# Three low parts of output weight chunks moved from VectorE to GpSimd in a hybrid decoder layer

## The chip, the cores and the metric

One core of a Trainium2 chip runs the kernel. The metric is the device time of one execution in microseconds. Engines are named as the profile names them: PE is TensorE, PEld its weight loads, DVE is VectorE, ACT is ScalarE, POOL is GpSimd, SP is SyncE, whose queue starts most transfers.

## The reference, cut to what matters

512 tokens of width 1024 go through one decoder layer. The normed input is multiplied by a wide `w_in`; one branch is sliding-window attention, the other gated linear attention. Their results are projected by `w_attn_branch` and `w_gla_branch`, gated and added, multiplied by `w_out`, and added to the stream; a mixture of experts follows.

```python
y_attn = swa_with_sinks(qa, ka, va, attn_sinks) @ w_attn_branch
y_gla = og.reshape(B, T, GLA_V_W) @ w_gla_branch
merged = jax.nn.sigmoid(gate_a) * y_attn + jax.nn.sigmoid(gate_g) * y_gla
h = h + (merged @ w_out) * valid[None, :, None]
xn2 = rms_norm(h, norm2_w).reshape(B * T, D)
```

## The kernel before

**Split products.** Each float32 product up to `w_out` is computed as three products of parts: high x high, high x low and low x high. The high part of a weight chunk is the chunk rounded to fp32r by ScalarE (line 1251, `whi`); the low part is the chunk minus its high part, by VectorE (line 1567, `wlo`). Both are 128 x 2048 elements for the chunks that matter here.

**Chunks and buffers.** The weights come in 26 chunks of 1 MB (the first is small). Chunks 18 and 20 are the two halves of `w_gla_branch`, 19 and 21 those of `w_attn_branch`, and 22 to 25 the four column quarters of `w_out`; `WO` is 22. There are two raw buffers: chunk c is loaded into `wraw[c % 2]`. SyncE waits, before it issues the load of chunk c, until the low part of chunk c - 2 is made (line 1141), in one queue in order. Chunks up to 21 share two pairs of high and low buffers; chunks 22 and 23 have pairs of their own, and 24 and 25 take the pairs of 20 and 21, so their high parts wait until the last unit of those chunks is multiplied (line 1244).

**The order.** One list, `SCHEDULE`, is written out by hand; every engine walks through it and does its part of each step. `("prep", c)` is both parts of a chunk, `("hi", c)` and `("lo", c)` one alone. `("unit", c, u)` is one product of chunk c: for chunks 18 to 21, 12 matmuls of 512 columns into a PSUM bank, for 22 to 25, 24 matmuls of 256 columns for one block of 128 tokens. Units take banks 0, 1 and 2 in turn, so TensorE can start a unit only when the unit three back has been evicted. The part of the list in question is

```python
s += [("prep", 21), ("unit", 20, 0), ("prep", 22), ("unit", 20, 1), ("unit", 20, 2), ("prep", 23), ("unit", 20, 3), ("hi", 24)]
s += [("unit", 21, u) for u in range(4)] + [("lo", 24), ("hi", 25)]
```

**Evictions.** VectorE evicts a unit of chunks 18 to 21 by multiplying the bank into the gate (line 1633). For chunks 19 and 21 it then adds the two branches (line 1637, both inputs in SBUF), ScalarE makes the high part of the sum (line 1297, `mhi`), and VectorE the low part (line 1639, `mlo`, both inputs in SBUF). A unit of the output chunks is added from its bank to `h` (line 1642).

**The first outputs.** Units (22, 0) and (23, 0) are multiplied together in 48 matmuls (`first_outputs`, lines 674 to 679) that wait for `mhi` and `mlo` slice by slice. Behind them come the transposes of `h` (line 916) and unit (24, 0), which needs the low part of chunk 24.

**GpSimd.** It makes reciprocal roots, rotary positions and the output norm of linear attention (all by one helper, line 1952) until about 170 us, then small copies; from 290 us it has nothing to do but one-column operations, until it gathers rows for the experts.

Of the kernel before, what the change touches and what calls it, by code (L numbers as in the profile page):

```python
# [16 lines left out]
F32 = mybir.dt.float32  # L17
# [4 lines left out]
ALU = mybir.AluOpType  # L22
# [47 lines left out]
WO = 22  # L70
# [121 lines left out]
def schedule():  # L192

    s = [("xin",), ("prep", 0), ("xT",), ("prep", 1), ("xm", 0)]
    s += [("unit", 0, 0), ("unit", 1, 0), ("xm", 1), ("prep", 2), ("unit", 1, 1), ("unit", 0, "m"), ("gates", 0)]
    s += [("prep", 3), ("unit", 2, 0), ("gates", 1), ("z",), ("unit", 2, 1), ("unit", 2, "m")]  # L200
    s += [("prep", 4)] + [("unit", 3, 0), ("decay",)] + [("unit", 3, u) for u in (1, 2, 3, "m")]
    s += [("prep", 5)] + [("unit", 4, u) for u in (0, 1, 2, 3, "m")]
    s += [("prep", 6), ("unit", 5, 0), ("kdm",), ("unit", 5, 1), ("kd", 0), ("unit", 5, 2), ("kd", 1), ("unit", 5, 3), ("kd", 2),
          ("unit", 5, "m"), ("krope",)]
    s += [("prep", 7), ("unit", 6, 0), ("kd", 3), ("kv", -1), ("unit", 6, 1), ("kv", 0), ("unit", 6, 2), ("kv", 1), ("unit", 6, 3)]
    s += [("prep", 8)]
    for b in range(NB):
        s += [("unit", 7, b)]
        if b < 3:
            s += [("kv", 2 + b)]  # L210
        if b == 1:
            s += [("qrope", 0)]
    s += [("kv", 5), ("kv", 6), ("qrope", 1)]
    s += [("prep", 9), ("unit", 8, 0), ("attT", 0), ("kT",), ("unit", 8, 1), ("attT", 1), ("qrope", 2)]
    s += [("unit", 9, 0), ("glao", 0), ("qT", 0), ("qrope", 3), ("unit", 8, 2), ("attT", 2)]
    s += [("unit", 9, 1), ("glao", 1), ("qT", 1), ("ognorm", 0), ("unit", 8, 3), ("attT", 3), ("prep", 10)]
    s += [("unit", 9, 2), ("glao", 2), ("ognorm", 1), ("unit", 9, 3), ("qT", 2), ("glao", 3), ("ognorm", 2), ("qT", 3), ("ognorm", 3)]

    pairs = [(b, i) for b in range(NB) for i in range(4)]

    def product(n):
        b, i = pairs[n]
        return [("PV", b, i)] + ([("onorm", b)] if i == 3 else [])

    for c in range(10, 18):
        s += [("prep", c + 1)]
        for u in range(2):
            n = 2 * (c - 10) + u
            b, i = pairs[n]
            s += [("unit", c, u)]  # L230
            if n >= 5 and i == 1:
                s += [("metaT", b - 1), ("S", b, i), ("PT", b, 0)] + product(n - 2)
            else:
                s += (product(n - 2) if n >= 2 else []) + [("S", b, i)]
                s += [("PT",) + pairs[n - 1]] if n >= 1 else [("vmeta",)]
            if i == 2:
                s += [("ogT", b)] + ([("oT", b - 1)] if b >= 1 else [])
            s += [("sig", c, u)]
    s += [("prep", 19), ("unit", 18, 0)] + product(14) + [("PT",) + pairs[15], ("unit", 18, 1), ("metaT", NB - 1)] + product(15)
    s += [("unit", 18, 2), ("oT", NB - 1), ("unit", 18, 3)]  # L240
    s += [("prep", 20)] + [("unit", 19, u) for u in range(4)]
    s += [("prep", 21), ("unit", 20, 0), ("prep", 22), ("unit", 20, 1), ("unit", 20, 2), ("prep", 23), ("unit", 20, 3), ("hi", 24)]
    s += [("unit", 21, u) for u in range(4)] + [("lo", 24), ("hi", 25)]
    for n in range(4 * NB):
        s += [("unit", WO + n % 4, n // 4)] + ([("lo", 25)] if n == 0 else [])
        s += [("hT", n - 1)] if n >= 1 else []
        s += [("rstd", (n - 4) // 4)] if n >= 4 and n % 4 == 0 else []
        s += [("logit", n - 2)] if n >= 2 else []
        s += [("rank", (n - 8) // 4)] if n >= 8 and n % 4 == 0 else []
        s += [("pick", (n - 9) // 4)] if n >= 9 and n % 4 == 1 else []  # L250
        s += [("rowhi", (n - 5) // 4)] if n >= 5 and n % 4 == 1 else []
        s += [("rowlo", (n - 6) // 4)] if n >= 6 and n % 4 == 2 else []
        s += [("route", (n - 5) // 4)] if n >= 5 and n % 4 == 1 else []
        s += [("weigh", (n - 6) // 4)] if n >= 6 and n % 4 == 2 else []
    s += [("rank", 2), ("hT", 15), ("pick", 2), ("rstd", 3), ("logit", 14), ("logit", 15)]
    s += [("select", 0, 0), ("select", 0, 1), ("select", 1, 0), ("rowhi", 3), ("route", 3), ("rank", 3), ("pick", 3), ("rowlo", 3)]
    s += [("select", 1, 1), ("select", 2, 0), ("select", 2, 1), ("select", 3, 0), ("select", 3, 1)]
    return s
# [6 lines left out]
def layer_kernel(nc, x, meta_tokens, norm1_w, w_in, q_norm_w, k_norm_w, attn_sinks, gla_gate_up, gla_gate_bias,  # L265
                 gla_norm_w, w_attn_branch, w_gla_branch, w_out, norm2_w, router_rows, norm2_rows,
                 expert_w_gate, expert_w_up, expert_w_down, table, triangle, rows_hbm, out):
    with ExitStack() as ctx:
# [3 lines left out]
        def sem(name):  # L272
            return ctx.enter_context(nc.semaphore(name))
# [35 lines left out]
        wraw = [at(f"wraw{i}", i * 8 * K1, [P, KT * CW]) for i in range(2)]  # L309
        whi = [at(f"whi{i}", (16 + 8 * i) * K1, [P, KT * CW], F32R) for i in range(2)]  # L310
# [130 lines left out]
        s_w = [sem(f"weights{i}_loaded") for i in range(2)]  # L441
        s_hi = sem("weights_hi")
        s_lo = sem("weights_lo")
        s_half_hi = sem("first_columns_hi")
        s_half_lo = sem("first_columns_lo")
        s_part = sem("first_parts_copied")
# [90 lines left out]
        def w_source(c):  # L537
            kind, c0, n, kt = CHUNKS[c]
            if kind == "wa":
                return w_attn_branch[0, :, c0:c0 + n].rearrange("(k p) n -> p k n", p=P)  # L540
            if kind == "wg":
                return w_gla_branch[0, :, c0:c0 + n].rearrange("(k p) n -> p k n", p=P)
            if kind == "wo":
                return w_out[0, :, c0:c0 + n].rearrange("(k p) n -> p k n", p=P)
            return w_in[0, :, c0:c0 + n].rearrange("(p k) n -> p k n", k=KT)

        def w_view(t, c):
            kind, c0, n, kt = CHUNKS[c]
            return t[:, 0:kt * n].rearrange("p (k n) -> p k n", k=kt)

        def split(t, c, own):
            return own if c == 0 else w_view(t[split_buffer(c)], c)
# [60 lines left out]
        def _(pe):  # L613
# [49 lines left out]
            def first_outputs():  # L663

                pair = []
                for c in (WO, WO + 1):
                    pe.wait_ge(s_lo, c + 1)
                    ps = banks.take(pe, "unit", ("unit", c, 0))
                    pair.append((ps, w_view(whi[split_buffer(c)], c), w_view(wlo[split_buffer(c)], c)))
                for ks in (range(KT - 1), (KT - 1,)):  # L670
                    for ps, wh, wl in pair:
                        for k in ks:
                            pe.wait_ge(s_mhi, k + 1)
                            nc.tensor.matmul(ps[:, 0:CW], mhi[:, 0, k, :], wh[:, k, :], start=(k == 0), stop=False)
                            nc.tensor.matmul(ps[:, 0:CW], mhi[:, 0, k, :], wl[:, k, :], start=False, stop=False)
                    for i, (ps, wh, wl) in enumerate(pair):
                        for k in ks:
                            pe.wait_ge(s_mlo, k + 1)
                            last = nc.tensor.matmul(ps[:, 0:CW], mlo[:, 0, k, :], wh[:, k, :], start=False, stop=(k == KT - 1))
                        if ks[-1] == KT - 1:  # L680
                            last.then_inc(banks.done(("unit", WO + i, 0)), 1)
# [3 lines left out]
            for step in SCHEDULE:  # L685
# [22 lines left out]
                elif kind == "unit":  # L708
# [8 lines left out]
                            first_units()  # L717
                        continue
                    if c == 1 and u == 1 or u == 0:
                        pe.wait_ge(s_lo, c + 1)  # L720
                    if c == 0 and u == "m":
                        pe.wait_ge(s_xlo, 1)
                    wh, wl = split(whi, c, gd_hi), split(wlo, c, gd_lo)
# [414 lines left out]
        def _(sp):  # L1138
            def load_w(c):
                if c >= 2:  # L1140
                    sp.wait_ge(s_lo, c - 1)
                sp.dma_start(w_view(wraw[c % 2], c), w_source(c)).then_inc(s_w[c % 2], 16)


# [63 lines left out]
        def _(act):  # L1208
# [29 lines left out]
            for step in SCHEDULE:  # L1238
# [169 lines left out]
                elif kind == "hT":  # L1408
                    n = step[1]
                    q, b = n % 4, n // 4  # L1410
                    if n in (0, 3):
                        act.wait_ge(s_lo, WO + (3 if n == 0 else 4))
                    if q == 0 and b >= 2:
                        act.wait_ge(*banks.filled(("logits", b - 2)))
                    act.wait_ge(*banks.filled(step))
# [80 lines left out]
        def _(dve):  # L1496
# [58 lines left out]

            for step in SCHEDULE:
                kind = step[0]
                if kind in ("prep", "lo"):
                    c = step[1]
                    wl, raw, wh = split(wlo, c, gd_lo), w_view(wraw[c % 2], c), split(whi, c, gd_hi)  # L1560
                    if c == 1:
# [385 lines left out]
        def _(pool):  # L1947
# [3 lines left out]
            def tt(o, a, b, op=ALU.mult):  # L1951
                return nc.gpsimd.tensor_tensor(o, a, b, op)  # L1952
# [26 lines left out]
            for step in SCHEDULE:  # L1979
# [6 lines left out]
                elif kind == "xm" and step[1] == 0:  # L1986
# [8 lines left out]
                    link(tt(tabm[:, 1, :], C("ssm", NM), qk_w[0:NM, 3, :]))  # L1995
                    tt(tri_r[:, :], k_tok[:, 0, :], k_tok[:, 0, :]).then_inc(s_tri, 1)
                    tt(router[:, :, :], router[:, :, :], norm2_r[:, :].unsqueeze(2).to_broadcast([P, KT, LOGITS])).then_inc(s_router, 1)
                elif kind == "krope":
                    for b in range(NB):
                        pool.wait_ge(*banks.emptied(("unit", 5, b)))  # L2000
# [118 lines left out]
```

## Time and profile before

| | us |
|---|---|
| median of 3 runs | 665.88 (665.67 to 666.65) |
| the profiled execution, its own time | 665.99 |
| its span in the profile | 664.2 |
| TensorE busy | 644.5 |
| VectorE busy | 390.1 |
| ScalarE busy | 214.6 |
| GpSimd busy | 107.8 |

The span is the time between the first and the last instruction that the profiler records; the execution's own time is a little longer. The branch projections of chunks 18 to 21 and the first outputs lie between 284 and 345 us, and the experts fill the time after about 400 us.

### The profile page before, as it was taken

To read this page: it belongs to the slowest core of one execution; us is meant where nothing else is said; L and a number is where in the kernel's file an instruction comes from. 1 tells how busy PE (TensorE), PEld (TensorE's weight loads), DVE (VectorE), ACT (ScalarE), POOL (GpSimd) and SP (SyncE) were. 2 spreads that over 40 slices of the span, in tenths; PEclk is the share of its full clock that TensorE was granted. 3 is DMA by queue.
4 is the path that set the end of the run, shared out by engine and by line. 5 is a ranking of instruction groups with operands and counts; after the bars stand their busy time and mean duration, and the time that the engine had idled before them with its cause. 6 is when DMAs were issued, how large, how long until landed. Compare 5 with 4: busy or idle time off the path is not lost.

```text
span 664.2 us, 10048 instructions
## 1 busy us (share of the span) xinstructions
PE 644.5 (97%) x3887; PEld 459.1 (69%) x3887; DVE 390.1 (59%) x721; ACT 214.6 (32%) x436; POOL 107.8 (16%) x168
## 2 busy tenths in 40 slices
PE   5799999999999999999989999999999999999998
PEld 3579999998787878778789995454444445453535
DVE  4648335688997979776765567444353535261605
ACT  6346222224444343432435475202020111110112
POOL 3300006899400000000000010201010101010010
PEclk9899999999999999999999999999999999999999
DMA  7432222302232211111554076999999999999943
GB/s 246 151 126 65 64 65 77 114 1 64 65 104 81 70 65 63 64 64 64 172 195 174 33 282 241 419 399 423 400 422 395 420 398 420 406 415 406 415 183 126
DMA packets 49793, 138.77 MB, mean 209 GB/s; under 512 B 6202, under 2 KB 28235, under 8 KB 41556
## 3 DMA queue, kind: packets, MB, share of 16 engines
q1 hardware_dynamic: 47298, 134.44, 53.1%
q0 software_dynamic: 2304, 3.64, 1.5%
q8 instruction: 31, 0.51, 0.3%
q14 instruction: 14, 0.11, 0.0%
q10 hardware_dynamic: 146, 0.07, 0.0%
HBM read 138.69 MB, written 4.19 MB: 215 GB/s over the span
## 4 chain that ended last, share of the span: by engine, by line
PE 87%; DVE 6%; ACT 3%; issue 2%; DMA 1%; POOL 0%; ACTq 0%; DVEq 0%
PE bank L1008 16%; PE bank L617 13%; PE bank L618 12%; PE bank L619 12%; PE bank L1022 8%; PE bank L1132 8%; PE bank L859 1%; DVE y_lo L1928 1%; PE bank L1033 1%; PE bank L961 1%; PE bank L892 1%; PE bank L927 1%; ACT whi L1251 1%; DVE sig_a L1637 1%; DVE sig_a L1633 1%
## 5 line engine op out<-in xcount | busy, mean ns | idle before, releaser
L1008 PE MATMUL bank<-w_pair,xgT 128*64 128x512 f32 x512 | 113.8, 596 | 0.0
L1008 PEld LDWEIGHTS bank<-w_pair,xgT 128*64 128x64 f32 x512 | 35.2, 137 | 66.4 <-issue 65.4
L1567 DVE TENSOR_TENSOR wlo<-wraw,whi 128x2048 fp32r<-128x2048 f32 (+1 forms) x25 | 56.4, 2258 | 19.9 <-ACT whi L1251 19.9
L617 PE MATMUL bank<-whi,xhi 128*128 128x256 f32 x224 | 64.4, 287 | 0.0
L619 PE MATMUL bank<-whi,xlo 128*128 128x256 f32 x224 | 62.9, 281 | 0.0
L618 PE MATMUL bank<-wlo,xhi 128*128 128x256 f32 x224 | 62.9, 281 | 0.0
L617 PE MATMUL bank<-xhi,whi 128*128 128x512 f32 x152 | 62.3, 410 | 0.0
L618 PE MATMUL bank<-xlo,whi 128*128 128x512 f32 x152 | 60.1, 395 | 0.0
L619 PE MATMUL bank<-xhi,wlo 128*128 128x512 f32 x152 | 59.7, 393 | 0.0
L1022 PE MATMUL bank<-w_pair,hT 128*64 128x512 f32 x256 | 58.1, 595 | 0.0
L1905 DVE SCALAR_TENSOR_TENSOR hg<-bank,pair_w,hs 128x256 f32<-128x256 f32 x16 | 7.7, 484 | 80.9 <-ACT hs L1472 80.9
L1251 ACT ACTIVATE whi<-wraw 128x2048 fp32r<-128x2048 f32 (+1 forms) x25 | 46.7, 1872 | 24.9 <-PE bank L626 11.1
L1472 ACT ACTIVATE hs<-bank 128x256 f32<-128x256 f32 x16 | 6.1, 383 | 135.6 <-PE bank L1008 135.6
L1941 DVE TENSOR_TENSOR h<-h,bank 128x512 f32<-128x512 f32 x64 | 41.4, 684 | 7.6 <-PE bank L1132 6.1
L1132 PE MATMUL bank<-y_hi,onehotT 128*128 128x512 f32 x112 | 44.2, 395 | 1.5 <-DVE y_lo L1928 1.5
L1132 PE MATMUL bank<-y_lo,onehotT 128*128 128x512 f32 x112 | 43.7, 390 | 0.0
L1928 DVE TENSOR_TENSOR y_lo<-bank,y_hi 128x512 fp32r<-128x512 f32 x32 | 20.6, 686 | 39.1 <-ACT y_hi L1485 39.1
L617 PEld LDWEIGHTS bank<-whi,xhi 128*128 128x128 f32 x224 | 42.1, 188 | 1.8 <-issue 1.4
L1952 POOL TENSOR_TENSOR pause<-pause 128x1 f32<-128x1 f32 x34 | 5.9, 195 | 223.2 <-PE bank L1002 184.2
L619 PEld LDWEIGHTS bank<-whi,xlo 128*128 128x128 f32 x224 | 42.2, 188 | 0.0
L618 PEld LDWEIGHTS bank<-wlo,xhi 128*128 128x128 f32 x224 | 42.1, 188 | 0.0
L1022 PEld LDWEIGHTS bank<-w_pair,hT 128*64 128x64 f32 x256 | 17.7, 137 | 33.3 <-issue 33.3
(333 smaller groups left out, 1304.7 us busy)
## 6 DMA issues: line engine op xcount, KB each, us to landing
w_pair<-in_expert_w_gate SPq DMA_DIRECT2D x32, 1024.0 KB
w_pair<-in_expert_w_up SPq DMA_DIRECT2D x32, 1024.0 KB
w_pair<-in_expert_w_down SPq DMA_DIRECT2D x32, 1024.0 KB, 17.5
wraw<-in_w_in SPq DMA_DIRECT2D x17, 1024.0 KB, 5.5
wraw<-in_w_out SPq DMA_DIRECT2D x4, 1024.0 KB, 5.1
h<-in_x SPq DMA_DIRECT2D x4, 512.0 KB, 5.1
wraw<-in_w_gla_branch SPq DMA_DIRECT2D x2, 1024.0 KB, 5.4
wraw<-in_w_attn_branch SPq DMA_DIRECT2D x2, 1024.0 KB, 5.1
```

What stands on the lines that cost most here:

```text
L617: nc.tensor.matmul(ps, lhi(k), rhi(k), start=(k == 0), stop=False)
L618: nc.tensor.matmul(ps, lhi(k), rlo(k), start=False, stop=False)
L619: last = nc.tensor.matmul(ps, llo(k), rhi(k), start=False, stop=(k == kt - 1))
L859: nc.tensor.matmul(ps[:, 0:width], q, k, start=True, stop=True).then_inc(banks.done(("S", b, i, j)), 1)
L1008: last = nc.tensor.matmul(tiles[GU_BANK[s]][j * SLOT:(j + 1) * SLOT, :].rearrange("p (f n) -> p f n", f=2), xgT[:, k, s * P + j * SLOT:s * ...
L1022: last = nc.tensor.matmul(tiles[DOWN_BANKS[s][half]][j * SLOT:(j + 1) * SLOT, :], hT[s][:, f, j * SLOT:(j + 1) * SLOT], we[s][j][2][:, f, ...
L1132: last = nc.tensor.matmul(tiles[SCATTER_BANKS[u % 4]][:, :], onehotT[i % 3][s][:, b, :], part[s][:, cols_], start=(s == 0 and part is y_hi ...
L1251: nc.scalar.activation(wh, raw, ACT.Copy).then_inc(s_hi, 1)
L1567: nc.vector.tensor_tensor(wl, raw, wh.bitcast(F32), ALU.subtract).then_inc(s_lo, 1)
L1905: nc.vector.scalar_tensor_tensor(hg[s][:, :], tiles[GU_BANK[s]][:, FF:2 * FF], pair_w[:, 2 * i + s:2 * i + s + 1], hs[s][:, :], ALU.mult, ...
L1928: last = nc.vector.tensor_tensor(y_lo[s][:, cols_], tiles[DOWN_BANKS[s][half]][:, :], y_hi[s][:, cols_].bitcast(F32), ALU.subtract)
L1941: nc.vector.tensor_tensor(h[:, b, cols_], h[:, b, cols_], tiles[bank][:, :], ALU.add).then_inc(s_add[u % 4], 1)
```

## The change

GpSimd makes the low parts of chunks 22, 23 and 24, with the same subtraction, and a semaphore of its own (`s_lo_wo`) counts them; the waits of TensorE, SyncE and ScalarE on these chunks go to that semaphore through `lo_done`. The low part of chunk 24 moves in the list from behind the units of chunk 21 to ahead of them. VectorE keeps the low part of chunk 25.

```diff
-    s += [("prep", 21), ("unit", 20, 0), ("prep", 22), ("unit", 20, 1), ("unit", 20, 2), ("prep", 23), ("unit", 20, 3), ("hi", 24)]
-    s += [("unit", 21, u) for u in range(4)] + [("lo", 24), ("hi", 25)]
+    s += [("prep", 21), ("unit", 20, 0), ("prep", 22), ("unit", 20, 1), ("unit", 20, 2), ("prep", 23), ("unit", 20, 3), ("hi", 24), ("lo", 24)]
+    s += [("unit", 21, u) for u in range(4)] + [("hi", 25)]
...
+        s_lo_wo = sem("output_weights_lo")
...
+        def lo_done(c):
+
+            if WO <= c < WO + 3:
+                return s_lo_wo, c - WO + 1
+            return s_lo, c + 1 if c < WO else c - 2
+
...
                 for c in (WO, WO + 1):
-                    pe.wait_ge(s_lo, c + 1)
+                    pe.wait_ge(*lo_done(c))
...
                     if c == 1 and u == 1 or u == 0:
-                        pe.wait_ge(s_lo, c + 1)
+                        pe.wait_ge(*lo_done(c))
...
             def load_w(c):
                 if c >= 2:
-                    sp.wait_ge(s_lo, c - 1)
+                    sp.wait_ge(*lo_done(c - 2))
...
                     if n in (0, 3):
-                        act.wait_ge(s_lo, WO + (3 if n == 0 else 4))
+                        act.wait_ge(*lo_done(WO + (2 if n == 0 else 3)))
...
-                if kind in ("prep", "lo"):
+                if kind in ("prep", "lo") and not WO <= step[1] < WO + 3:
...
+                elif kind in ("prep", "lo") and WO <= step[1] < WO + 3:
+                    c = step[1]
+                    pool.wait_ge(s_hi, c + 1)
+                    tt(split(wlo, c, gd_lo), w_view(wraw[c % 2], c), split(whi, c, gd_hi).bitcast(F32), ALU.subtract).then_inc(s_lo_wo, 1)
```

## Rows read from the trace of the kernel before

**Rows 1.** The page, busy time of each engine with its share of the span:

```profile
PE 644.5 (97%) x3887; PEld 459.1 (69%) x3887; DVE 390.1 (59%) x721; ACT 214.6 (32%) x436; POOL 107.8 (16%) x168
```

**Rows 2.** Timeline of TensorE, 325 to 343 us: start, duration, instruction, idle time before:

```profile
325.36 0.39 PE L619 MATMUL bank<-ohi,wlo 128*128 128x512 f32 x1
...
328.08 0.39 PE L619 MATMUL bank<-ohi,wlo 128*128 128x512 f32 x1
329.23 0.50 PE L617 MATMUL bank<-ohi,whi 128*128 128x512 f32 x1 [0.76 <-DVE sig_g L1633]
...
335.46 0.35 PE L674 MATMUL bank<-whi,mhi 128*128 128x256 f32 x1 [0.48 <-DVE sig_a L1633]
...
338.89 1.84 PE L679 MATMUL bank<-whi,mlo 128*128 128x256 f32 x14
...
342.63 0.44 PE L916 MATMUL bank<-cst,h 128*128 128x128 f32 x2 [1.19 <-DVE h L1642]
```

**Rows 3.** Timeline of VectorE, 326 to 343 us:

```profile
326.28 2.29 DVE L1567 TENSOR_TENSOR wlo<-wraw,whi 128x2048 fp32r<-128x2048 f32 x1 [3.08 <-ACT whi L1251]
...
331.20 0.69 DVE L1639 TENSOR_TENSOR mlo<-sig_a,mhi 128x512 fp32r<-128x512 f32 x1 [0.70 <-ACT mhi L1297]
331.81 0.68 DVE L1633 TENSOR_TENSOR sig_a<-bank,sig_a 128x512 f32<-128x512 f32 x1
...
334.52 0.68 DVE L1633 TENSOR_TENSOR sig_a<-bank,sig_a 128x512 f32<-128x512 f32 x1
...
339.96 2.28 DVE L1567 TENSOR_TENSOR wlo<-wraw,whi 128x2048 fp32r<-128x2048 f32 x1
342.16 0.42 DVE L1642 TENSOR_TENSOR h<-bank,h 128x256 f32<-128x256 f32 x1
```

**Rows 4.** Groups of GpSimd by shape: busy us, mean ns of one, idle before:

```profile
L1952 POOL TENSOR_TENSOR q_tok<-n_x,n_t 128x512 f32<-128x512 f32 x4 | 5.2, 1294 | 0.3
...
L1952 POOL TENSOR_TENSOR n_x<-n_x,tab 128x256 f32<-128x256 f32 x2 | 1.5, 732 | 0.2
```

**Rows 5.** Timelines of GpSimd and VectorE, 99 to 131 us:

```profile
99.62 1.04 POOL L1952 TENSOR_TENSOR n_x<-k_tok,rstd 128x512 f32<-128x512 f32 x1
99.90 2.91 DVE L1567 TENSOR_TENSOR wlo<-wraw,whi 128x2048 fp32r<-128x2048 f32 x1 [1.34 <-ACT whi L1251]
100.74 2.81 POOL L1952 TENSOR_TENSOR n_t<-n_x,tab 128x128 f32<-128x128 f32 x2
...
104.45 0.87 POOL L1952 TENSOR_TENSOR n_t<-n_x,tab 128x128 f32<-128x128 f32 x2
...
129.35 1.04 POOL L1952 TENSOR_TENSOR n_x<-q_tok,rstd 128x512 f32<-128x512 f32 x1
129.80 0.42 DVE L1627 TENSOR_TENSOR rgs<-bank,rgs 128x256 f32<-128x256 f32 x1
```

**Rows 6.** Timeline of ScalarE, 314 to 332 us:

```profile
314.97 3.71 ACT L1251 ACTIVATE whi<-wraw 128x2048 fp32r<-128x2048 f32 x2
324.33 1.92 ACT L1251 ACTIVATE whi<-wraw 128x2048 fp32r<-128x2048 f32 x1 [5.66 <-DMA wraw<-in_w_out]
327.66 1.91 ACT L1251 ACTIVATE whi<-wraw 128x2048 fp32r<-128x2048 f32 x1 [1.41 <-DMA wraw<-in_w_out]
330.53 0.63 ACT L1297 ACTIVATE mhi<-sig_a 128x512 fp32r<-128x512 f32 x1 [0.96 <-DVE sig_a L1637]
```

**Rows 7.** The raw weight buffers from 300 to 345 us, transfers from issue to landing:

```profile
DMA to landing us min/median/max: 4.9/5.1/5.6
```

**Rows 8.** TensorE's timeline, and stretches with busy time and PEclk, its granted clock:

```profile
10.64 4.47 PE L699 MATMUL bank<-cst,xr 128*128 128x128 f32 x24 [4.14 <-DVE xr L1578]
...
20.44 3.32 PE L645 MATMUL bank<-xhi,gdp 128*48 128x512 f32 x8 [3.92 <-DVE xlo L1585]
...
10.60:15.00 4.40, 4.36 (x24) 4.12 (x24) 3.57 (x5) 3.73 (x8) 2.43 (x3) 1.00 1.06 318
...
20.80:24.00 3.20, 3.20 (x10) 1.66 (x9) 2.55 (x4) 0.00 (x0) 1.31 (x3) 0.50 0.86 293
```

## The prediction

> **What bounds the kernel now.** I began with the page: TensorE is busy 97% of the span [rows 1]. So whatever delays TensorE is paid in full, and what another engine saves is worth nothing unless TensorE was waiting for it. The edits touch one stretch, 314 to 345 us, and I read TensorE's timeline there. It waits three times for VectorE to empty a bank: 0.76 us before 329.23, 0.48 us before 335.46 and 1.19 us before 342.63 [rows 2]. VectorE's timeline shows what is in front: the eviction of unit (20, 3) stands behind the low part of chunk 23 (326.28, 2.29 us), that of unit (22, 0) at 342.16 behind the low part of chunk 24 (339.96) [rows 3]. Between the two, VectorE and ScalarE run one serial chain for each unit of chunk 21: multiply (L1633), add (L1637), ScalarE's high part (L1297), low part (L1639), then the next unit's multiply. Its multiplies start 2.71 us apart (331.81, 334.52) [rows 3]. TensorE needs 2.72 us for a unit too (325.36 to 328.08 are the last matmuls of two units) [rows 2], but it has finished two units when the chain begins, so the chain sets when the first output units run.
>
> **What is taken off VectorE.** Three low parts of 2.3 us, 6.9 us in all [rows 3]. Only what TensorE waited for can come back. The waits inside chunk 21 vanish only if the chain starts earlier. The last can shrink alone: TensorE's last matmul ends at 342.63 - 1.19 = 341.45, and it goes on 0.47 us after an eviction's start (342.16 to 342.63) [rows 2, 3]. With nothing in front it would go on at 341.9, **0.7 us gained**. The first low part (chunk 22) frees VectorE for evictions that TensorE hardly waited for: nothing.
>
> **What GpSimd takes for one low part.** No row shows 128x2048 there. Its operations with two full SBUF inputs take 0.73 us at 256 elements a partition and 1.29 at 512 [rows 4], 2.19 ns for each further element: 1.29 + 1536 x 0.00219 = 4.65 us, my value, since it has both inputs full like these rows. Bounds: four times the cheapest 512 row, 1.04 [rows 5], 4.2 us, and four times 1.29, 5.2 us. The Trainium skill (GPSIMD Engine Reference, Elementwise — side-by-side cycle accounting) gives 4497 ns for a tensor_tensor of this size, which no run here shows; by it the sum below would be 0.3 us less.
>
> **The port.** The stretch near 100 us shows the two engines holding each other off [rows 5]. A multiply on GpSimd ran 99.62 to 100.66; VectorE's low part came at 99.90 and took 2.91 us, not 2.29: it did its work after GpSimd had ended. GpSimd's next two multiplies took 2.81 us, where the same pair takes 0.87 at 104.45: the first waited until VectorE's low part ended at 102.81. So each waits for the other's whole instruction. VectorE's L1627, with one input in a bank, took 0.42 us inside a multiply on GpSimd (129.35 to 130.39), as long as the eviction at 342.16 of the same size with nothing beside it [rows 3, 5]. Multiplies into the gates (L1633) and adds into h (L1642) are of that kind and pass. L1637 and L1639 have both inputs in SBUF like the low parts, so they can be held off. That 4.65 us are held as 1.04 us were is extrapolated from these rows. The Trainium skill (SBUF — State Buffer, Who interferes with whom) says so for any length: whoever issues second blocks fully when VectorE has two SBUF inputs and GpSimd reads SBUF; were the port shared instead, rival 3 would hold.
>
> **The new order, step by step.**
> - Low part 22. High parts 21 and 22 run from 314.97 to 318.7 [rows 6]; low part 21 ends on VectorE at 314.97 + 1.9 + 2.3 = 319.2 and holds GpSimd off until then. GpSimd ends at 323.8. SyncE's queue has the load of chunk 24 behind this semaphore (both chunks use one raw buffer), so it is issued at 323.8. Loads land 4.9 to 5.6 us after issue, 5.1 in the middle [rows 7]: high part 24 starts at 328.9 instead of 327.66 and ends at 330.8. Behind it in ScalarE's queue is the first L1297 of chunk 21, at 330.53 before [rows 6]. This delay alone makes that 0.3 us late.
> - Low part 23. High part 23 ends at 324.33 + 1.92 = 326.25 as before [rows 6], since its load hangs on low part 21. GpSimd starts at 326.3 and ends at 330.95. VectorE, free now, evicts (20, 3) near 323 and multiplies (21, 0) when its last matmul (325.36) has ended [rows 2]; the add comes at about 326.6, finds the port taken and runs 330.95 to 331.6. ScalarE's part follows to 332.3. The load of chunk 25 waits in SyncE's queue until 331.0 and lands by 336.6; it is wanted only behind the last L1297: hidden.
> - Low part 24, now in GpSimd's queue ahead of chunk 21. Its high part is done at 330.8, so it waits only for the port, and has it from 331.55 to 336.2. **The L1639 of (21, 0) comes at 332.4 and is held off until 336.2**; it was at 331.20 [rows 3]. The chain shifts by **5.0 us**; behind it GpSimd is idle and the period stays.
> - TensorE runs (21, 2) and (21, 3) without a wait and falls idle near 333.9. The first outputs need the bank of (21, 2): 335.46 + 5.0 = 340.5. Their 48 matmuls take 6.0 us at full clock (335.46 to 341.45) [rows 2]. The chain ends at 339.96 + 5.0 = 345.0, in time for the last six.
> - The clock. After 3.92 us of idle time before 20.44 the granted clock was 0.50 through 24.00; after 4.14 us before 10.64 it stayed 1.00 [rows 8]. These are the levels 1.2 and 2.4 GHz. The new idle time, 6.6 us, is longer than both. 256-column matmuls start every 0.12 us here (14 in 1.84) [rows 2], so 0.24 at half clock; the 3.6 us from 20.44 to 24.00 hold 15 of them instead of 30, **1.8 us lost**, counted in full because TensorE is then last.
> - The low part of chunk 25 stays on VectorE behind the eviction of (22, 0), and its high part shifts with the chain: nothing more.
>
> **Sum.** 5.0 (chain) - 0.7 (last eviction) + 1.8 (clock) = +6.1 us. The profiled execution's own time, 665.99, is 1.8 over its span of 664.2 and 0.1 over the median 665.88. The span would be 670.3, the time **672.0**. TensorE has little idle time left in which a shift could hide [rows 1], so I carry it to the end one to one. Without cover there is one more price: were the load of chunk 25 not hidden, each tenth after 339.2 would count.
>
> **Rivals.**
> 1. *Port held, clock kept.* The 4.14 us that kept the clock speak for it, the longer idle time against it: 5.0 - 0.7 = +4.3, **670.2**.
> 2. *VectorE slips in ahead of low part 24*, if low part 23 runs some tenths longer. Then the add of (21, 1) is held, its multiply passing free. Its start, 0.7 us behind 331.81, becomes 332.4 + 4.65 = 337.05: shift 4.5 in place of 5.0. 671.5 or 669.7, inside the range of the two cases.
> 3. *No hold-up; this one ends on the other side.* If VectorE can read beside GpSimd's long subtract, only the later load of chunk 24 costs, 0.3 us (0 to 0.5 over the landings), against 0.7 gained: -0.4, **665.5**, at best 665.2. For it speaks that VectorE's queue, the cause of all three waits, is relieved; against it both hold-ups of [rows 5]. It decides at 331.9: up to there a start of the first L1639 costs no more than the 0.7 brings. The Trainium skill (Perfetto Trace Analysis, Optimizing Scalar/DVE Operations) says that offloading to GpSimd may make sense where VectorE is saturated, though it might not help for the shared port; this case is the first half of that sentence.
> 4. *GpSimd is slower than linear.* Each tenth above 5.2 us counts twice, as low parts 23 and 24 follow each other; at 6 us **674.7**.
>
> **How the numbers follow.** Forecast 0.54, rival 1 0.28 (rival 2 divided between them), rival 3 0.12, rival 4 0.06. The subtract's bounds, 4.2 and 5.2 us, move the shift by 2 x (-0.45) and 2 x 0.55: 671.1 to 673.1 for the forecast, 669.3 to 671.3 for rival 1. The range 669.0 to 673.6 takes both in, with half a microsecond above for the clock staying low longer than 3.6 us, and leaves out rivals 3 and 4. 0.2% (1.3 us) is about what a measurement of this kernel tells from no change; rival 3 lies within it mostly: faster 0.05, same 0.08, slower 0.87.
>
> **What would show it.** Right: subtracts of about 4.65 us on GpSimd, the first and third longer by their waits; L1637 of (21, 0) recorded with near 5 us and L1639 with near 4.4; TensorE idle over 6 us before the first outputs, a granted clock of 0.5 behind that, and its L916 near 348.7. Wrong: an L1639 of usual length beside a running subtract, the first outputs before 337, or a full clock behind the idle time.

## The result, and the profile after

The changed kernel is slower: 672.44 us against 666.26 (medians of 4 executions each), ratio 1.0088 with a 95% interval of 1.0072 to 1.0103, so 4.8 to 6.9 us. The profiled execution has a span of 669.8 us, 5.6 over that of before.

The timeline of VectorE in the changed kernel, same columns as before. Line numbers are 7 higher there: L1574 is the low part of a weight chunk, L1640 the multiply from the bank, L1644 the add, L1646 the low part of the sum, L1649 the add into `h`. It answers to [rows 3].

```profile
319.07 1.88 DVE L1640 TENSOR_TENSOR sig_g<-bank,sig_g 128x512 f32<-128x512 f32 x3
...
326.40 4.97 DVE L1644 TENSOR_TENSOR sig_a<-sig_a,sig_g 128x512 f32<-128x512 f32 x1
332.06 4.26 DVE L1646 TENSOR_TENSOR mlo<-sig_a,mhi 128x512 fp32r<-128x512 f32 x1 [0.70 <-ACT mhi L1304]
336.25 0.68 DVE L1640 TENSOR_TENSOR sig_a<-bank,sig_a 128x512 f32<-128x512 f32 x1
...
338.96 0.68 DVE L1640 TENSOR_TENSOR sig_a<-bank,sig_a 128x512 f32<-128x512 f32 x1
...
347.82 0.42 DVE L1649 TENSOR_TENSOR h<-bank,h 128x256 f32<-128x256 f32 x1 [3.35 <-PE bank L686]
```

Two instructions of 0.69 us are recorded with 4.97 and 4.26 us, while the three multiplies from banks at 319.07 take no longer than usual. Nothing is idle time here and no wait is named: a hold at the port shows only as a duration that is too long. GpSimd's timeline lies beside it. The first subtract is recorded with 4.91 us, 0.3 over the 4.60 of experiment 2; it came while VectorE's own low part (316.87 to 319.16) still ran. The other two follow each other:

```profile
318.72 4.91 POOL L1959 TENSOR_TENSOR wlo<-wraw,whi 128x2048 fp32r<-128x2048 f32 x1 [31.91 <-ACT whi L1258]
326.20 9.58 POOL L1959 TENSOR_TENSOR wlo<-wraw,whi 128x2048 fp32r<-128x2048 f32 x2 [2.57 <-ACT whi L1258]
```

The add is asked for at 326.40 and done at 331.37, just behind the end of the second subtract (326.20 + 4.6); the low part of the sum is asked for at 332.06 and done at 336.32, just behind the end of the third (326.20 + 9.58). ScalarE (answers to [rows 6]) shows that the later load of chunk 24 had no part in it: the high part of chunk 24 starts 1.0 us later than before but ends at 330.58, 0.8 us before L1304 runs, and L1304 waits for the add.

```profile
328.66 1.92 ACT L1258 ACTIVATE whi<-wraw 128x2048 fp32r<-128x2048 f32 x1 [2.54 <-DMA wraw<-in_w_out]
331.40 0.63 ACT L1304 ACTIVATE mhi<-sig_a 128x512 fp32r<-128x512 f32 x1 [0.82 <-DVE sig_a L1644]
```

TensorE (answers to [rows 2]) idles 6.17 us before the first outputs, and its last wait, for the eviction of (22, 0), has shrunk from 1.19 to 0.40 us:

```profile
339.90 0.55 PE L681 MATMUL bank<-whi,mhi 128*128 128x256 f32 x1 [6.17 <-DVE sig_a L1640]
...
343.24 0.41 PE L682 MATMUL bank<-wlo,mhi 128*128 128x256 f32 x1
343.45 0.41 PE L681 MATMUL bank<-whi,mhi 128*128 128x256 f32 x1
...
344.98 0.28 PE L682 MATMUL bank<-wlo,mhi 128*128 128x256 f32 x1
345.10 0.28 PE L681 MATMUL bank<-whi,mhi 128*128 128x256 f32 x1
...
348.30 0.44 PE L923 MATMUL bank<-cst,h 128*128 128x128 f32 x2 [0.40 <-DVE h L1649]
```

The matmuls start 0.21 us apart first and 0.12 from 344.5 on. The stretches of the changed kernel (busy time per engine, the granted clock third from the end) say why; they answer to [rows 8]:

```profile
337.00:337.50 0.50, 0.00 (x0) 0.00 (x0) 0.50 (x1) 0.00 (x0) 0.00 (x0) 1.00 0.00 0
337.50:338.00 0.50, 0.00 (x0) 0.00 (x0) 0.15 (x1) 0.31 (x1) 0.00 (x0) 0.67 0.00 0
338.00:338.50 0.50, 0.00 (x0) 0.00 (x0) 0.15 (x1) 0.32 (x1) 0.00 (x0) 0.50 0.00 0
...
344.00:344.50 0.50, 0.50 (x4) 0.50 (x3) 0.47 (x1) 0.50 (x1) 0.00 (x0) 0.51 0.00 0
344.50:345.00 0.50, 0.50 (x7) 0.50 (x6) 0.00 (x0) 0.50 (x1) 0.00 (x0) 1.00 0.00 0
```

The 5.6 us add up from these lines. The multiply of (21, 1) moved from 331.81 to 336.25 and the first outputs from 335.46 to 339.90: **+4.4**. Their 48 matmuls took 339.90 to 347.90 = 8.0 us instead of 6.0: **+2.0**. The last wait is 0.8 us shorter: **-0.8**. TensorE's L923 starts at 348.30, before at 342.63: +5.7, and this is carried to the end.

### The profile page after: what moved, and what is told of

The parts are those of the page before. It is cut to its first block, busy times and chain, and to the rows that moved or that the text cites. A ratio compares the mean times of both kernels' runs of the same rounds, so it can differ in the third digit from the quotient of the medians.

```text
span 669.8 us, 10048 instructions
## 1 busy us (share of the span) xinstructions
PE 647.0 (97%) x3887; PEld 462.4 (69%) x3887; DVE 391.3 (58%) x718; ACT 214.9 (32%) x436; POOL 122.5 (18%) x171
## 4 chain that ended last, share of the span: by engine, by line
PE 89%; DVE 6%; ACT 2%; issue 2%; POOL 0%; DMA 0%; ACTq 0%; DVEq 0%
PE bank L1015 16%; PE bank L624 13%; PE bank L625 12%; PE bank L626 12%; PE bank L1029 8%; PE bank L1139 8%; PE bank L866 1%; DVE y_lo L1935 1%; DVE sig_a L1644 1%; PE bank L1040 1%; PE bank L968 1%; PE bank L899 1%; PE bank L934 1%; PE bank L1023 1%; PE bank L831 1%
## 5 line engine op out<-in xcount | busy, mean ns | idle before, releaser
L1574 DVE TENSOR_TENSOR wlo<-wraw,whi 128x2048 fp32r<-128x2048 f32 (+1 forms) x22 | 49.6, 2253 | 16.8 <-ACT whi L1258 16.8
```

The costliest lines, as they stand in the source:

```text
L1574: nc.vector.tensor_tensor(wl, raw, wh.bitcast(F32), ALU.subtract).then_inc(s_lo, 1)
```

## The experiments

Each was run beside the kernel before on the same chip; ratios are against that, spans against the 664.2 us of the profile before. Where the set of chunks on GpSimd changes (experiments 2, 3 and 6), the counts in `lo_done` are changed to match, which the diffs here do not show. Two theories stood against each other: that the shared port held VectorE, the third subtract above all, with the fallen clock behind it; and that it was the work itself, coming late on a slower engine (the later load, or the new place in the list).

**1. The place in the list undone.**

```diff
-    s += [("prep", 21), ("unit", 20, 0), ("prep", 22), ("unit", 20, 1), ("unit", 20, 2), ("prep", 23), ("unit", 20, 3), ("hi", 24), ("lo", 24)]
-    s += [("unit", 21, u) for u in range(4)] + [("hi", 25)]
+    s += [("prep", 21), ("unit", 20, 0), ("prep", 22), ("unit", 20, 1), ("unit", 20, 2), ("prep", 23), ("unit", 20, 3), ("hi", 24)]
+    s += [("unit", 21, u) for u in range(4)] + [("lo", 24), ("hi", 25)]
```

> As the changed kernel, but the low part of chunk 24 stands in the list behind the units of chunk 21 again (still on GpSimd). GpSimd has no step of its own between the two places, so its queue is the same: I expect no difference from the changed kernel, +5.6 to +6.2 us over before, the second and third subtract back to back from 326.2 to 335.8. If the new place in the list were the cause of the loss, it would go back to +0.5 or below.

Measured: 671.83 us against 666.09, ratio 1.0072 (1.0053 to 1.0091). Its two subtracts follow each other as in the changed kernel, in 9.59 us from 327.26 on, and TensorE idles 6.02 us; the span is 670.1, +5.9. That is no difference from the changed kernel, as expected: the place in the list does nothing on GpSimd, which has no other work there.

The 5.9 are made up differently, though. Near 20 us the granted clock was 0.50 for 6.8 us in this profile, against 3.4 in those of before and of the changed kernel, and the stretch began 1.2 us later (ScalarE's high parts of chunks 21 and 22 at 316.17, in the changed kernel at 314.93). In exchange the clock was low for only 2.9 us after work had resumed, and the 48 matmuls took 7.3 us instead of 8.0.

**2. Only the third low part on GpSimd.**

```diff
-                if kind in ("prep", "lo") and not WO <= step[1] < WO + 3:
+                if kind in ("prep", "lo") and not WO + 2 <= step[1] < WO + 3:
...
-                elif kind in ("prep", "lo") and WO <= step[1] < WO + 3:
+                elif kind in ("prep", "lo") and WO + 2 <= step[1] < WO + 3:
```

> Low parts 22 and 23 stay on VectorE, only that of chunk 24 is GpSimd's, ahead of the chain of chunk 21. Port theory: GpSimd starts at 329.6 when high part 24 ends and holds the add of (21, 0) (L1637, due at 329.81) until 334.1: chain later by 4.2 us, 0.8 us back at the last eviction, +3.4 us over before with TensorE's clock kept, +5.4 if its idle time of about 4.7 us ahead of the first outputs makes the clock fall. Rival (the loss is the later load of chunk 24 behind the slower first subtract): nothing is later here and 0.7 us is won, -0.7.

Measured: 671.09 us against 666.09, ratio 1.0075 (1.0054 to 1.0095): most of the loss. The add of (21, 0), asked for 0.01 us after the subtract began, shows it in the timelines of VectorE and GpSimd of this kernel:

```profile
329.23 5.13 DVE L1644 TENSOR_TENSOR sig_a<-sig_a,sig_g 128x512 f32<-128x512 f32 x1
```

```profile
329.22 4.60 POOL L1959 TENSOR_TENSOR wlo<-wraw,whi 128x2048 fp32r<-128x2048 f32 x1 [42.68 <-ACT whi L1258]
```

TensorE idled 4.94 us before the first outputs and the clock fell here too (0.50 from 339 to 343 us). The span is 669.2, +5.0, near the expected +5.4 for the clock fallen. The rival that the later load was to blame is out: no load was later here.

**3. The first two on GpSimd, the third on VectorE in its old place.** The same two lines as in experiment 2 with `WO <= step[1] < WO + 2`, and the list as before.

> GpSimd makes low parts 22 and 23, VectorE that of chunk 24 in its old place. Port theory: the add of (21, 0) is held until 330.7 by low part 23, the low part L1639 of (21, 0) is at 332.06 of usual length instead of 331.20, so the chain is 0.9 us late, the last eviction stands behind low part 24 again, no long idle time and no fall of the clock: +0.9 us over before. If instead each subtract on GpSimd cost a third of the loss, +3.8.

Measured: 666.92 us against 666.09, ratio 1.0010 (1.0001 to 1.0020); span 664.9, +0.7. The low part of (21, 0) runs without a hold and TensorE's wait at the end is back, in the timelines of VectorE and of TensorE:

```profile
326.48 4.76 DVE L1644 TENSOR_TENSOR sig_a<-sig_a,sig_g 128x512 f32<-128x512 f32 x1
331.94 0.69 DVE L1646 TENSOR_TENSOR mlo<-sig_a,mhi 128x512 fp32r<-128x512 f32 x1 [0.70 <-ACT mhi L1304]
```

```profile
336.20 0.36 PE L681 MATMUL bank<-whi,mhi 128*128 128x256 f32 x1 [2.40 <-DVE sig_a L1640]
343.38 0.44 PE L923 MATMUL bank<-cst,h 128*128 128x128 f32 x2 [1.18 <-DVE h L1649]
```

The add was held 4.1 us (4.76 instead of 0.69), nearly as long as in the changed kernel, and cost only 0.7: before the change the add came 3.3 us later anyway (329.81 instead of 326.48), because VectorE made this low part itself. What a hold costs depends on what was due behind it.

**4. The third operation only writes.** GpSimd sets the low buffer of chunk 24 to zero three times instead of subtracting, so the low part of this chunk is left out of the product.

```diff
+                    if c == WO + 2:
+                        for _ in range(2):
+                            link(nc.gpsimd.memset(wlo[split_buffer(c)][:, :].bitcast(F32), 0.0))
+                        nc.gpsimd.memset(wlo[split_buffer(c)][:, :].bitcast(F32), 0.0).then_inc(s_lo_wo, 1)
+                        continue
```

> As the changed kernel, but GpSimd's third operation is replaced by three memsets of zero into the same low buffer, some 5.4 us that only write: chunk 24's low part is left out of the product. Port theory with a hold by reads: L1639 of (21, 0) runs at 332.06 with its usual 0.69 us beside them, TensorE starts the first outputs near 336.3 at full clock, chain +0.9, last eviction -0.75: +0.1 us over before. If any busy GpSimd holds VectorE's two-input operations, or if the loss is that the low part comes late on GpSimd, the chain is 5 us late as before and the time +5.6 or more.

Measured: 667.35 us against 666.09, ratio 1.0011 (1.0000 to 1.0022); span 665.6. GpSimd is busy from 330.71 to 336.25 and reports the buffer ready 0.5 us later than with the subtract (335.78), and L1646 falls inside this time with its usual length (timelines of GpSimd and VectorE):

```profile
330.71 3.68 POOL L2010 MEMSET wlo<- 128x2048 f32 x2
334.45 1.80 POOL L2011 MEMSET wlo<- 128x2048 f32 x1
```

```profile
331.94 0.69 DVE L1646 TENSOR_TENSOR mlo<-sig_a,mhi 128x512 fp32r<-128x512 f32 x1 [0.70 <-ACT mhi L1304]
```

So a busy GpSimd does not by itself hold VectorE, and a low part that is ready late is not the cause either. The memset differs from the subtract in that it reads nothing, but it is also another instruction; no run tells the two apart. The Trainium skill (SBUF — State Buffer, Who interferes with whom) says that a VectorE instruction with two SBUF inputs contends with a GpSimd instruction that reads SBUF, and not with one that only writes it; the 0.69 us here beside 4.26 us in the changed kernel agree with it.

What I missed is the clock. I expected +0.1 and the profile has +1.4, because the granted clock fell though TensorE had been idle for only 2.43 us, while experiment 3 kept it after 2.40. It fell near 337.75, 1.5 us after work had resumed, and the 48 matmuls took 7.5 us instead of 6.0. Not every execution of this kernel seems to have done so, though only one was kept as a trace: of the ten, three had spans of 663.9 to 664.2 us and a mean granted clock of 0.997, which is the expected time, and six had 665.5 to 665.7 and 0.995, as the profiled one. The stretch 339 to 341 us of this kernel:

```profile
339.00:341.00 2.00, 2.00 (x11) 2.00 (x11) 1.09 (x2) 1.57 (x2) 0.00 (x0) 0.50 0.00 0
```

and of experiment 3:

```profile
339.00:341.00 2.00, 2.00 (x19) 2.00 (x18) 1.30 (x3) 1.57 (x2) 0.00 (x0) 1.00 0.00 0
```

**5. TensorE kept busy in the idle time.**

```diff
+                pe.wait_ge(s_hi, WO + 1)
+                for _ in range(24):
+                    nc.tensor.matmul(tiles[7][:, :], whi[2][:, 0:P], whi[2][:, 0:512], start=True, stop=True)
```

> As the changed kernel, with 24 matmuls of 512 columns (24 x 0.227 = 5.4 us) into an unused bank ahead of the first outputs, in the idle time of 6.2 us; they delay nothing. If 2.0 us of the loss are the fallen clock, the 48 matmuls of the first outputs take 6.0 us again, the granted clock stays 1.00, and the time is 2.0 us below the changed kernel: +3.6 over before. If the clock costs nothing, no difference.

Measured: 669.59 us against 665.72, ratio 1.0057 (1.0042 to 1.0072), span 667.6. That is 2.2 us below the changed kernel by the spans and about as much by the ratios, with more work done. The holds are there as before (4.79 and 4.31 us); the clock is 1.00 throughout the stretch and the 48 matmuls take 6.0 us (339.83 to 345.82). In TensorE's timeline (line numbers are 3 higher again) L674 is the added work:

```profile
333.62 5.60 PE L674 MATMUL bank<-whi 128*128 128x512 f32 x24
339.83 0.36 PE L684 MATMUL bank<-whi,mhi 128*128 128x256 f32 x1 [0.61 <-DVE sig_a L1643]
...
346.22 0.44 PE L926 MATMUL bank<-cst,h 128*128 128x128 f32 x2 [0.40 <-DVE h L1652]
```

**6. Only the first low part on GpSimd.** As experiment 3, with `step[1] < WO + 1`.

> GpSimd makes the low part of chunk 22 alone, in a stretch in which VectorE has after its own low part only work from banks; 23 and 24 are VectorE's. High part 24 starts 0.9 us later (328.6), which leaves L1297 of (21, 0) within 0.1 us of its place: no change, 0.0 +- 0.3 us. If the later load had a price of its own, +0.9.

Measured: 665.84 us against 665.72, ratio 1.0002 (0.9993 to 1.0012): no difference. The profile has a span of 665.0, but it was 1.0 us late already at the start of the stretch (ScalarE's high parts at 316.01), again with the clock at 0.50 for 6.8 us near 20 us. While the subtract runs, VectorE has only multiplies from banks to do, and they pass: three of them in a row take 1.88 us beside it (from 320.15, the subtract from 319.80), as in the changed kernel at 319.07, and 0.6 us from start to start is their usual pace (328.49 and 329.09 in the kernel before).

**7. Nothing on GpSimd, the list reordered.** On the kernel before, VectorE makes the low part of chunk 23 behind the multiplies that TensorE waits for:

```diff
-    s += [("prep", 21), ("unit", 20, 0), ("prep", 22), ("unit", 20, 1), ("unit", 20, 2), ("prep", 23), ("unit", 20, 3), ("hi", 24)]
-    s += [("unit", 21, u) for u in range(4)] + [("lo", 24), ("hi", 25)]
+    s += [("prep", 21), ("unit", 20, 0), ("prep", 22), ("unit", 20, 1), ("unit", 20, 2), ("hi", 23), ("unit", 20, 3)]
+    s += [("unit", 21, 0), ("lo", 23), ("hi", 24)] + [("unit", 21, u) for u in range(1, 4)] + [("lo", 24), ("hi", 25)]
```

> The kernel before with nothing on GpSimd, only the list changed: the low part of chunk 23 stands behind units (20, 3) and (21, 0) and high part 24 behind L1297 of (21, 0). TensorE's wait before (21, 2) goes, the rest of the chain ends about 1 us earlier although low part 23 is now inside it: first outputs at about 334.4 instead of 335.5, last eviction 0.9 us earlier: -0.9 us. If VectorE's queue was not what TensorE waited for, 0.

Measured: 664.98 us against 665.72, ratio 0.9992 (0.9983 to 1.0001), so not clear of no change by the timing; the profile has a span of 662.8, and inside the stretch the first outputs start at 334.25 instead of 335.46 and L916 at 341.43 instead of 342.63. Of these 1.2 us, 0.2 were there before the stretch began (ScalarE's high parts at 314.80 instead of 314.97), which leaves 1.0. The direction and the size in the profile are near the expected -0.9; the timed gain is not shown to differ from nothing.

**8. As 7, and the chain of the branch units overlapped.** In chunks 19 and 21 VectorE makes the low part of a unit's sum behind the multiply and add of the next unit.

```diff
-                            dve.wait_ge(s_mhi, j + 1)
-                            nc.vector.tensor_tensor(mlo[:, :, j, :], by_block(t), mhi[:, :, j, :].bitcast(F32), ALU.subtract).then_inc(s_mlo, 1)
+                            for i in ([j - 1] if u else []) + ([j] if u == 3 else []):
+                                dve.wait_ge(s_mhi, i + 1)
+                                nc.vector.tensor_tensor(mlo[:, :, i, :], by_block(sig_a[:, i, :]), mhi[:, :, i, :].bitcast(F32), ALU.subtract).then_inc(s_mlo, 1)
```

> As reorder, and in chunks 19 and 21 VectorE's low part of a unit's sum (L1639) comes behind the multiply and add of the next unit, so it no longer stands idle for ScalarE's high part: 2.0 us of work a unit instead of a chain of 2.72. TensorE runs into the first outputs without a wait (333.8 instead of 335.5) and the eviction of (22, 0) has at most a part of low part 24 in front: -2.4 us against before, with the clock kept. If the chain was not the limit, no better than reorder.

Measured: 662.75 us against 665.72, ratio 0.9962 (0.9948 to 0.9975): 1.7 to 3.5 us faster than before, 1.2% faster than the changed kernel, and the best of all. The multiplies are 2.3 us apart in its VectorE timeline where they were 2.7, and TensorE comes to L916, behind the first outputs, 3.3 us earlier (L1643 is the add into `h` here):

```profile
328.65 0.68 DVE L1633 TENSOR_TENSOR sig_a<-bank,sig_a 128x512 f32<-128x512 f32 x1
...
330.92 0.69 DVE L1633 TENSOR_TENSOR sig_a<-bank,sig_a 128x512 f32<-128x512 f32 x1 [0.25 <-issue]
...
333.28 0.69 DVE L1633 TENSOR_TENSOR sig_a<-bank,sig_a 128x512 f32<-128x512 f32 x1 [0.34 <-PE bank L619]
```

```profile
339.32 0.44 PE L916 MATMUL bank<-cst,h 128*128 128x128 f32 x2 [0.40 <-DVE h L1643]
```

The last multiply, of (21, 3), waits for TensorE now, and TensorE goes from chunk 21 into the first outputs without a wait: the chain was the limit and no longer is. About 1.5 us of the 3.3 were gained in chunk 19 already, since ScalarE's high parts begin at 313.51 instead of 314.97.

## Why the prediction was right, and where its sizes were off

The forecast was +6.1 us; the profile has +5.6 and the timing 4.8 to 6.9. By its steps:

- **Last eviction, -0.7**: the wait went from 1.19 to 0.40 us, -0.8.
- **One subtract, 4.65 us**: 4.60 recorded where nothing stood in the way (experiment 2). The line through two rows at 256 and 512 elements held to 2048. The Trainium skill (GPSIMD Engine Reference, Elementwise — side-by-side cycle accounting) has 4497 ns for an add of this size; the subtract recorded here is 2% above it.
- **Low part 22 and the load of chunk 24**: high part 24 was expected at 328.9 and came at 328.66. It was hidden in the changed kernel, because the held add kept L1304 back longer than that.
- **The port**: both holds came where they were expected, the add recorded with 4.97 us ("near 5") and the low part with 4.26 ("near 4.4"). That an instruction of 4.6 us holds as one of 1.0 does was extrapolated; the changed kernel and experiment 2 show it, and in experiment 4 memsets, which only write, did not hold.
- **The chain, +5.0**: it was +4.4. This is the term that was mis-sized. I let the add delay the third subtract by its full 0.6 us; the pair took 9.58 us, so the gap was 0.4. VectorE's held instruction was also done 0.54 us after GpSimd's recorded end (335.78 to 336.32), 0.15 less than its own length of 0.69. With a start 0.1 earlier and a subtract 0.05 shorter each, that is the missing 0.6.
- **The clock, +1.8**: +2.0. The clock was low for 4.6 us after work resumed, not 3.6, but a 256-column matmul then started every 0.21 us and not every 0.24. Two errors nearly cancelled, and that the sum came out near is in part luck: in experiment 1, with nearly the same idle time, the same term was 1.3 us. That the clock would fall at all was a judgement between two rows; experiments 3 and 4 show that the length of the idle time does not settle it. Experiment 5 gave 2.2 us back by filling the idle time.
- **Rivals**: rival 3, no hold-up, is out by the recorded durations; rival 1, clock kept, is what experiment 5 made (+3.8 by its ratio, +3.4 by its span, where 4.3 was worked out). Rival 2 did not come: the add of (21, 1) has its usual 0.69 us at 336.96. Rival 4 did not either, by the 4.60 us. In rival 3 the prediction counts this case as one of a saturated VectorE; it was not, being busy for 59% of the span [rows 1].
- **The rest one to one**: +5.7 at L923, +5.6 at the end.

The prediction gave the first low part no price and did not price the second alone; together they cost 0.7 us in the profile (experiment 3). It also counts three waits of TensorE for VectorE from 314 to 345 us; there is a fourth, 0.24 us before 319.85, which the change leaves as it was. Taking 6.9 us of work off VectorE brought back only the 0.8 of the last wait, since what TensorE waited for was the order in VectorE's queue and a serial chain, and both can be mended without a third engine (experiment 8).

## What to carry to other kernels

Before work that reads SBUF is moved from VectorE to GpSimd, list VectorE's instructions that have both inputs in SBUF in the time that the GpSimd instruction will take, and count a hold to its end for the first of them, behind which everything in VectorE's queue waits; then ask what that queue would have been doing, as experiment 3 paid 0.7 us for a hold of 4.1. The multiplies with an input in PSUM passed, so a stretch of bank evictions is the place for such work (experiment 6). If the loss opens an idle time on TensorE of some microseconds, add what the following matmuls cost at half clock; and look first whether the waits come from the order of a queue.

## What was not expected of the hardware

The clock does not follow the length of the last idle time alone. After 2.43 us it fell (experiment 4), after 2.40 us in nearly the same timeline it did not (experiment 3), and after 4.14 us in the kernel before it stayed [rows 8]. Executions of one kernel differ too: the spans and mean clocks of experiment 4 come in two groups 1.4 us apart. What decides between them is open; so an idle time of 2 to 4 us is to be priced both ways. At half clock the 256-column matmuls started 0.213 us apart against 0.12 at full, a ratio of 1.8 and not 2.
